# Sums of squares of the first norm on ScalarE, from a token-major x loaded early

## The edit

The squares, their sums on GpSimd, the two matmuls with the ones and GpSimd's scaling of two x chunks go. VectorE scales all four chunks. `x_main` and `x_halo` are queued after the piece with index 3 in place of index 11. ScalarE squares both with an accumulated sum per token, after the third piece's split, and takes the roots from there; later counts on `square_done` rise by two.

```diff
-X_AFTER = UNITS
+X_AFTER = SLAB_WISE
...
-            pool.wait_ge(cols_loaded, 16)
-            per = KD // X_CHUNKS
-            for c in range(X_CHUNKS):
...
-                if c >= X_BEGUN:
-                    pool.tensor_tensor(x_scaled[:, k, :], x_in[:, k, :],
...
-                pool.tensor_tensor(x_squares[:, k, :], x_in[:, k, :], x_in[:, k, :], ALU.mult).then_inc(squares_step, 1)
-
-            tiles, sums_done = KD, X_CHUNKS
-            while tiles > 1:
...
-                pool.tensor_tensor(x_squares[:, 0:tiles, :], x_squares[:, 0:tiles, :], x_squares[:, tiles:2 * tiles, :],
...
-                if n == GATE_UP[0] + 1:
-                    first_sums()
...
-            act.wait_ge(first_ss_done, 1)
-            root(N_FFN1, own_rows, None, SS_BANK[own_rows, 0:1])
-            root(N_FFN1_HALO, halo_rows, None, SS_HALO_BANK[halo_rows, 0:1])
+            act.wait_ge(x_loaded, 16)
+            square(N_FFN1, own_rows, x_main[:, :])
+            act.wait_ge(x_halo_loaded, 16)
+            act.wait_ge(square_done, 1)
+            square(N_FFN1_HALO, halo_rows, x_halo[halo_rows, :])
+            root(N_FFN1, own_rows, 1)
+            root(N_FFN1_HALO, halo_rows, 2)
             for n in range(SLAB_WISE, RESULTS_FROM):
                 hi(n)
...
             x_first_lo(1)
-            for k in range(1, SLABS):
-                lo_first(0, k)
+            x_begin(2)
+            lo_first(0, 1)
+            lo_first(0, 2)
+            x_begin(3)
+            lo_first(0, 3)
...
-            rstd(N_FFN1, own_rows, 1, SS_BANK[own_rows, 0:1])
-            rstd(N_FFN1_HALO, halo_rows, 2, SS_HALO_BANK[halo_rows, 0:1])
+            rstd(N_FFN1, own_rows, 1)
+            rstd(N_FFN1_HALO, halo_rows, 2)
```

## What the kernel has to compute

```python
x = x + 0.5 * swiglu(rmsnorm(x, ffn1_norm), w_gate, w_up, w_down)       # D_FF = 2816
x = x + sink_window_attention(rmsnorm(x, mix_norm), w_qkv, b_qkv, sinks, w_o, b_o)
x = x + 0.5 * swiglu(rmsnorm(x, ffn2_norm), w_gate2, w_up2, w_down2)
return rmsnorm(x, final_norm)
# rmsnorm(x, w) = x * rsqrt(mean(x * x) + eps) * w;  swiglu(h) = (silu(h @ wg) * (h @ wu)) @ wd
```

## Where the time went without the edit

| profiled execution | |
|---|---|
| its span, core 0 (all cores 352.0 to 354.4) | 354.4 us |
| mean granted TensorE clock of core 0 | 0.968 |
| TensorE matmul busy | 315.6 us (89%) |
| VectorE, ScalarE, GpSimd busy | 260.4, 209.8, 75.1 us |
| DMA moved | 83.95 MB, 237 GB/s over the span |
| `x_main` and `x_halo`, issue to landing | 23.5 and 24.1 us |

### Its profile

One profiled execution on the slowest core, in us unless ns is written; L12 is line 12 of the kernel. 1 busy time (PEld: TensorE's weight loads), 2 busy tenths in 40 slices (PEclk: granted clock), 3 DMA queues, 4 the chain that ended last, 5 costly groups with the idle time before them and its releaser, 6 DMA issues.

```text
span 354.4 us, 4688 instructions; the slowest of 8 cores (352.0 to 354.4 us)
## 1 busy us (share of the span) xinstructions
PE 315.6 (89%) x1446; PEld 254.3 (72%) x1446; DVE 260.4 (73%) x260; ACT 209.8 (59%) x257; POOL 75.1 (21%) x31
## 2 busy tenths in 40 slices
PE   4779999999999999999987928995998989989992
PEld 4558788888888877888876827664875767867882
DVE  1898996966776775455465995677679999998924
ACT  2649867855555566432194637681697868688402
POOL 2550000000000000000052975055032522417000
PEclk9999999999999999999998978896999999999998
DMA  6999999976999666666294953256799999999101
GB/s 86 287 308 342 343 288 365 346 260 218 225 287 332 229 198 200 229 239 237 65 289 144 293 160 117 80 189 209 210 311 328 332 323 278 338 334 344 51 2 59
DMA packets 13783, 83.95 MB, mean 237 GB/s; under 512 B 1664, under 2 KB 2560, under 8 KB 4288
## 3 DMA queue, kind: packets, MB, share of 16 engines
q1 hardware_dynamic: 13472, 83.43, 74.2%
q10 hardware_dynamic: 288, 0.22, 0.2%
HBM read 83.12 MB, written 0.52 MB: 236 GB/s over the span
## 4 chain that ended last, share of the span: by engine, by line
PE 66%; DVE 8%; ACT 8%; issue 7%; DMA 5%; SPq 3%; POOL 2%; DVEq 0%; ACTq 0%; POOLq 0%
PE bank L352 60%; DMA raw<-weights 5%; ACT hi_w L685 5%; DVE lo_w L904 2%; SPq L280 2%; DVE xT L958 2%; POOL lo_w L342 2%; DVE xT_halo L954 1%; PE bank L441 1%; PE bank L531 1%; PE bank L445 1%; PE bank L599 1%; PE bank L538 1%; PE bank L526 1%; DVE soft L1004 1%
## 5 line engine op out<-in xcount | busy, mean ns | idle before, releaser
L904 DVE TENSOR_TENSOR lo_w<-raw,hi_w 128x2048 fp32r<-128x2048 f32 x61 | 159.1, 2626 | 26.3 <-ACT hi_w L685 25.9
L685 ACT ACTIVATE hi_w<-raw 128x2048 fp32r<-128x2048 f32 x73 | 137.9, 1916 | 18.7 <-PE bank L352 16.5
L352 PE MATMUL bank<-hi_w,xT 128*128 128x512 f32 x384 | 111.8, 405 | 11.8 <-DVE xT L958 4.9
L352 PEld LDWEIGHTS bank<-hi_w,xT 128*128 128x128 f32 x384 | 71.8, 193 | 29.1 <-issue 14.3
L342 POOL TENSOR_TENSOR lo_w<-raw,hi_w 128x2048 fp32r<-128x2048 f32 x12 | 60.6, 5061 | 82.3 <-ACT hi_w L685 82.3
L352 PE MATMUL bank<-lo_w,xT 128*128 128x512 f32 x192 | 53.3, 400 | 0.9 <-DVE lo_w L904 0.7
L352 PE MATMUL bank<-hi_w,hT 128*128 128x512 f32 (+1 forms) x188 | 49.1, 383 | 0.0
L352 PEld LDWEIGHTS bank<-lo_w,xT 128*128 128x128 f32 x192 | 36.7, 194 | 9.6 <-issue 2.0
L352 PEld LDWEIGHTS bank<-hi_w,hT 128*128 128x128 f32 x188 | 33.8, 188 | 7.4
L352 PE MATMUL bank<-hi_w,xT_halo 128*128 128x512 f32 x88 | 35.3, 401 | 0.0
L338 POOL TENSOR_TENSOR x_main<-x_main,rows 128x1024 f32<-128x1024 f32 x1 | 2.4, 2377 | 155.2 <-ACT shifted L702 155.2
(11 more groups left out here) (129 smaller groups left out, 297.2 us busy)
## 6 DMA issues: line engine op xcount, KB each, us to landing
raw<-weights SPq DMA_DIRECT2D x73, 1024.0 KB, 7.9
raw<-weights SPq DMA_DIRECT2D x12, 256.0 KB, 8.4
rows<-rows_in SPq DMA_DIRECT2D x1, 1792.0 KB, 15.2
x_in<-x_turned_in SPq DMA_DIRECT2D x4, 192.0 KB, 7.4
x_main<-x_own SPq DMA_DIRECT2D x1, 512.0 KB, 23.5
out_dram<-scaled SPq DMA_DIRECT2D x2, 160.0 KB, 2.2
x_halo<-x_before SPq DMA_DIRECT2D x1, 256.0 KB, 24.1
out_dram<-shifted ACTq DMA_DIRECT2D x1, 192.0 KB, 2.3
```

Source lines behind the costliest of these rows:

```text
L352: return pe.matmul(bank[:, part], lhs, rhs, start=first, stop=last, skip_group_check=True)
L685: act.activation(hi_w[n % HI_RING][:, :, :], raw[n % RAW_RING][:, :, :], ACT.Copy).then_inc(hi_done, 1)
L904: dve.tensor_tensor(lo_w[n % RAW_RING][:, :, :], raw[n % RAW_RING][:, :, :], hi_w[n % HI_RING][:, :, :].bitcast(F32), ALU.subtract).then_i ...
```

## Timing with the edit

Slower: a run takes 0.94% more time than it did.

| | before | with the change |
|---|---|---|
| median of 20 runs | 361.37 us (354.80 to 380.47) | 360.98 us (359.92 to 387.21) |
| ratio | 1 | 1.0094, 95% interval 1.0062 to 1.0126 |
| ratio, the same two kernels beside each other once more | 1 | 1.0004, interval 0.9984 to 1.0024 (medians 361.55 and 361.63) |
| profiled execution, span of the slowest core | 354.4 us | 359.0 us (core 3) |
| profiled execution, span of the fastest core | 352.0 us | 354.0 us |

The kernel before ends near 355 us in a few executions and near 361 us in most; the change ends near 361 us in nearly all. The ratio depends on which of the two it meets, and the experiments say where they come from.

What follows compares the result with a forecast made beforehand. A serial chain from the first norm's roots, not TensorE's work, was taken to bound the kernel; roots ending 1.4 us later at 28.2 gave 360.6 + 1.4 = 362 us, range 359 to 380.

Steps and rivals of the forecast that it cites:

- the landing of x: Opening: the halo's x lands at about 25.6 us, 26.5 with unevenness; the first norm's roots end 1.4 us later.
- the serial chain from the roots: Opening: weight split, SiLU, shift, next split and halo's hidden units follow the roots, until TensorE goes on at 36.47 us.
- TensorE's earlier start on the third weight piece: Opening: without GpSimd sharing, TensorE reaches the third piece about 3 us earlier; the gain ends at the fourth, none counts.
- unevenness between engines: DMA in the opening: moves the landing of the halo's x from about 25.6 to 26.5 us.
- the square of a core's own tokens: ScalarE in the opening: the main square, about 1.05 us, falls before the halo's x lands at 26.5 us.
- a later root moves everything behind it: From 36.47 to about 173 us the waits are TensorE alone, so the roots' 1.4 us delay adds to 360.6.
- x held up behind the later weights: Slower case: x takes 23.5 us from issue, lands at 35.5, roots end at 37.2, kernel 371 us; slower overall 0.10.

## Afterwards

### Why the prediction was right and wrong

**The main cause.** The change makes the first norm's roots wait for the token-major x. On a core that keeps its TensorE clock (a mean granted clock of 0.935 or more) the kernel ends 3.4 us later: 356.7 us, the mean of 220 cores, against 353.3 of 124, about the 0.9% of the ratio. With squares that read data already on the chip, and all else as in the change, such cores ended at 354.7 us, so the wait is 2.0 us of the 3.4. That the medians still agree (361.37 and 360.98 us) has a second cause, 220 us later: in 35 of 38 executions of the kernel before, run beside the variants told of here, some pairs of cores (0 and 1, 2 and 3, ...) have a mean granted clock below 0.935 and end at 358.9 us (180 of 304 cores), which sets the time near 361 us. No such execution of that kernel was profiled; in the profiles of its variants such cores are granted 0.81 from 260 to 300 us on. With the change only 4 of 224 cores fall so low. In the change the landing of x sets the two cores of a pair apart (pairs that keep the clock end 3.3 us from each other on average, in the kernel before 1.9), and distance keeps the clock: with one core of each pair delayed and nothing else, 64 of 64 cores kept it, and with both delayed by the same instructions 8 of 24. That the change keeps its clock by this distance is inferred from there, not shown. Its other parts alone do not keep it: with the early loads alone 38 of 80 cores fell, with ScalarE's squares that do not wait 10 of 24.

**Right: the serial chain from the roots decides the opening.** The forecast was that a later root moves the weight splits, SiLU and the halo's hidden units behind it by as much. They moved as a block: the roots ended 5.0 us later on the slowest core, and so did the hidden units (40.94 against 35.98). TensorE's earlier start on the third weight piece, forecast at 3 us, came (23.1 against 26.1 us) and was lost in a 6.02 us standstill ahead of the fourth, as forecast.

**Wrong in size: the landing of x.** The forecast had the halo's x landed at 26.5 us and the roots 1.4 us late (its own terms add up to 28.1 us and 1.3, not 28.2 and 1.4). The squares of the halo started at 26.0 to 30.0 us, 27.9 in the mean, and the roots ended 3.1 us late in the mean (29.7 against 26.6). The step that failed was to count the bytes up to x in the queue, 5.8 MB, and divide by the rate: on the slowest core 7.2 MB had moved when x was complete, and 6.8 to 7.3 on the eight cores. The 0.9 us that the forecast added for unevenness between engines came from no row; the squares started 1.4 us beyond it in the mean, and 3.5 on the slowest core. On three cores it was the square of a core's own tokens, forecast to be over by then, that was still running when the halo's x landed; `x_main` came late too. The first block (the first feed-forward layer, up to TensorE's first transposes of the new x) ended 2.9 us later, at 176.0 against 173.1 us in the mean of the cores. With the squares reading data that was there already it ended at 174.0 us. The squares themselves cost nothing: without the wait the roots ended no later than before.

**Left out: the weights behind x.** In the kernel before, the chain that ended last holds this line (start, us, what):

```profile
11.80 17.98 DMA raw<-weights
```

It is the fifth weight piece, landed at 29.78 us, only 1.4 us ahead of its split at 31.15. The forecast put 768 KB ahead of it and had no term for that; at the 320 GB/s that it reckons with they take 2.5 us, an estimate that makes the piece about 1 us late. With the early loads alone, the squares still on GpSimd, the first block ended at 174.2 us, 1.1 us late. In the change the longer wait for x covers this; it is the part that stays when the wait is taken away.

**Wrong: "a later root moves everything behind it", up to the time.** That holds to the end of the first block and for cores that keep the clock. It does not hold for the slowest core, on which the time is read: the 360.6 us to which the delay was added was not the opening plus work at full clock, but mostly the end of cores that lose clock after 250 us. The profile of the kernel before could not show that. Its slowest core spans 354.4 us, and times lie 1.5 to 2.0 us above the slowest span, so it shows an execution of about 356 us in which every core kept the clock, not one of the three times known then. That the forecast of 362 us lay close to the measured 360.98 is luck: two errors partly cancel, a delay taken at 1.4 us instead of 3.4, and no term for the clock that was kept.

**Not the way it came:** x held up behind the later weights for the 23.5 us of the kernel before, with 371 us. It did come later than its place in the queue says, but the halo's x took 14.4 to 17.3 us from issue to landing, and the roots ended at 27.8 to 31.8 us, not at 37. With x one weight piece later in the queue the kernel took 368.9 and 369.8 us, but there the roots ended at 31.9 to 35.1 us, and 10 of 16 cores had lost clock.

**Open.** Why a pair whose cores run closer together loses clock in some executions and not in others: in the profiled execution of the kernel before, the pairs were at most 1.2 us apart at the end of the first block and all kept it. How far apart is enough is not measured either; in the profiled executions below 370 us every pair that was 3.0 us or more apart there kept the clock, those below went both ways.

### What to carry to other kernels

A sum that a long serial chain waits for should be taken from data that is already on the chip; here a small transfer queued behind 5 MB was complete only when 1.0 to 1.5 MB queued behind it had moved too. On eight cores the time is that of the slowest core: read every core's span and granted clock before and after, and compare cores at like clock, or a loss in one stage and a gain in the clock will pass for "no change". Look also whether the profile is of an execution like those that set the median. Cores that run the same stretch in step may get less clock than cores some microseconds apart (here 8 of 24 kept it with all cores late, 64 of 64 with every other one late).

### What was not expected of the hardware

Within a pair one core got its data sooner: in the repeated run of the change the first square started at 24.0, 24.7, 24.4 and 24.2 us on one core of each pair and at 28.8, 28.5, 28.5 and 28.9 us on the other, though all cores queue the same transfers.
